# A hybrid recurrent trunk on one core: the projections' order of steps written out, and the mean of the layer norm handled by other engines

## What was changed

The order of the steps in the second part of the projections (tiles 23 to 30 in `PROJ_ORDER`) came from a rule that spread projection tiles among the `rw` steps; now it is a written list. Around the last tiles the old rule gave `28 rw 19 cv rw 20 rv 21 22 rw 29 30 rw`; the list has `28 rv 19 cv 20 rw 21 cv 22 rw 29 rv 30 rw`.

In the norm, ScalarE squares the mean straight from its PSUM bank, behind the load of the activation table; VectorE computes the variance first and copies the mean to `MN` behind it. Both banks are told apart by a semaphore of their own. VectorE's splits of the chunks for the next stage move from ahead of the wait for the inverse root to behind the second normalised tile. `rows`, where ScalarE does it within a norm, comes behind the inverse root. In the last norm GpSimd subtracts the mean from tiles 4 to 7, and VectorE from tiles 0 to 3.

```diff
--- before.py
+++ after.py
@@ -88,9 +88,7 @@
 
 LEVELS = (6, 6, 3)
 
-RW_PRE = (2, 2, 2, 2, 3, 3, 2, 2, 2)
-RW_TWICE = (3, 5, 7)
-CV_AT = (4, 9, 12, 15, 18)
+PROJ_MIXED = ("rw 23 24 rw 25 26 rw cv 11 12 rw 13 rv 14 cv 15 rw 16 17 cv 27 rw 28 rv 19 cv 20 rw 21 cv 22 rw 29 rv 30 rw").split()
 
 RW_INVERSE = 9 + 2 * (max(LEVELS) - 1)
 
@@ -194,12 +192,8 @@
     out = after([step for steps in tiles for step in steps], folds)
     steps, left = product(("down", L, 0), 0, in_gaps[0])
     out += steps
-    rest = [("proj", L, t) for t in PROJ_ORDER[NRW:]]
-    for k in CV_AT:
-        rest.insert(k, ("cv", L))
     out += after([("proj", L, t) for t in PROJ_ORDER[:NRW]], left)
-    out += spread([slot for k, w in enumerate(RW_PRE)
-                   for slot in ([(("rw", L), 1), (("rv", L), w - 1)] if k in RW_TWICE else [(("rw", L), w)])], rest)
+    out += [("proj", L, int(name)) if name.isdigit() else (name, L) for name in PROJ_MIXED]
     rw, gl, ml = [("rw", L)], [("gl", L)], [("ml", L)]
     first = ml + gl + [("cv", L)] + (ml + gl) * (GL_FIRST - 1) + ml * (ML_FIRST - GL_FIRST)
     together = spread([(rw[0], int(k > 1)) for k in range(RW_INVERSE)], first)
@@ -660,7 +654,7 @@
 
         half_bank, proj_bank = {}, {}
 
-        var_bank = {}
+        var_bank, mean_bank = {}, {}
         low_bank = {}
 
         def at(name, v):
@@ -2179,9 +2173,10 @@
                         bV.close()
                         means.append(bank)
                     pe.wait_ge(sem("z_ready"), (s + 1) * DT)
-                    mm(means[0][:, 0:TOK], con("mean1024", P), ZT[:, DT - 1], start=False, stop=True).then_inc(sem("bankV_full"), 1)
+                    mean_bank[s] = means[0]
+                    mm(means[0][:, 0:TOK], con("mean1024", P), ZT[:, DT - 1], start=False, stop=True).then_inc(sem("mean_full"), 1)
                     pe.wait_ge(sem("sq_ready"), (s + 1) * DT)
-                    mm(means[1][:, 0:TOK], con("mean1024", P), SQ[:, DT - 1], start=False, stop=True).then_inc(sem("bankV_full"), 1)
+                    mm(means[1][:, 0:TOK], con("mean1024", P), SQ[:, DT - 1], start=False, stop=True).then_inc(sem("mean_full"), 1)
 
                 pe.wait_ge(sem("c_ready"), 2)
                 mixers = {}
@@ -2302,10 +2297,12 @@
 
                 def norm(s):
                     nc.scalar.preload_act_table_set("natural_log_exp_and_others")
+                    act.wait_ge(sem("mean_full"), 2 * s + 1)
+                    A.do(activation(VR[:], mean_bank[s][:, 0:TOK], ACT.Square), sem("mean_squared"))
+                    act.wait_ge(sem("var_ready"), s + 1)
+                    rsqrt(A, VR[:], sem("sd_ready"))
                     if s in THREE:
                         rows(*THREE[s])
-                    act.wait_ge(sem("var_ready"), s + 1)
-                    rsqrt(A, VR[:], sem("sd_ready"))
                     modulate(s + 1 if s < 3 * DEPTH - 1 else None, s)
                     if s % 3 != 0 and s < 3 * DEPTH - 1:
                         nc.scalar.preload_act_table(ACT.Silu)
@@ -2450,6 +2447,8 @@
                     for t in range(DT + 1):
                         if t < DT and after is not None:
                             V.do(tt(ZT[:, t], ZT[:, t], VR[:], ALU.mult), sem("zn_ready"))
+                            if t == 1:
+                                split_to(n_next + LOCK - 1)
                         if s is not None and t >= 1:
                             u = t - 1
                             vec.wait_ge(sem("xm_prompt"), s * DT + u + 1)
@@ -2460,7 +2459,9 @@
                             V.do(tt(XL[:, u], XM[:, u], XH[:, u].bitcast(F32), ALU.subtract), sem("x_split"))
                             if after is None:
                                 split_to(min(t, LOCK - 1))
-                        if after is not None and t < DT - 1:
+                        if s is None and DT // 2 - 1 <= t < DT - 1:
+                            vec.wait_ge(sem("centered"), t + 2 - DT // 2)
+                        elif after is not None and t < DT - 1:
                             V.do(tt(ZT[:, t + 1], ZT[:, t + 1], MN[:], ALU.subtract))
                             V.settle()
 
@@ -2482,18 +2483,17 @@
                     split_to(m + LOCK - 1)
 
                 def norm(s):
-                    bank = fV.take()
-                    V.do(nc.vector.tensor_copy(MN[:], bank[:, 0:TOK]), sem("bankV_free"))
-                    V.settle()
-                    V.do(tt(VR[:], MN[:], MN[:], ALU.mult))
-                    V.settle()
-                    bank = fV.take()
-                    V.do(tt(VR[:], bank[:, 0:TOK], VR[:], ALU.subtract), sem("bankV_free"))
+                    mean = fV.take((sem("mean_full"), 2 * s + 1))
+                    bank = fV.take((sem("mean_full"), 2 * s + 2))
+                    vec.wait_ge(sem("mean_squared"), s + 1)
+                    V.do(tt(VR[:], bank[:, 0:TOK], VR[:], ALU.subtract))
                     V.settle()
                     V.do(ts(VR[:], VR[:], 0.0, LN_EPS / ALPHA ** 2, ALU.max, ALU.add), sem("var_ready"))
-                    V.do(tt(ZT[:, 0], ZT[:, 0], MN[:], ALU.subtract))
-
-                    split_to(n_next + LOCK - 1)
+                    V.do(nc.vector.tensor_copy(MN[:], mean[:, 0:TOK]), sem("bankV_free"))
+                    V.settle()
+                    V.mark(sem("mean_ready"))
+                    V.do(tt(ZT[:, 0], ZT[:, 0], MN[:], ALU.subtract), sem("bankV_free"))
+
                     vec.wait_ge(sem("sd_ready"), s + 1)
                     V.settle()
                     modulate(s + 1 if s < 3 * DEPTH - 1 else None, s)
@@ -2608,6 +2608,9 @@
                         if s % 3 == 1:
                             mix_pool(pool, G)
                         sums(s)
+                pool.wait_ge(sem("mean_ready"), 3 * DEPTH)
+                for t in range(DT // 2, DT):
+                    G.do(nc.gpsimd.tensor_tensor(ZT[:, t], ZT[:, t], MN[:], ALU.subtract), sem("centered"))
 
 
 # ---- launch: the host only lays data out (transposes, tiles, zero padding) --------------
```

## The program it belongs to

```python
def _layer(x, c, st, prm):
    mods = (jax.nn.silu(c) @ ada_w + ada_b).reshape(B, 3, 3, 1, D_MODEL)
    modulate = lambda t, i: t * (1.0 + mods[:, i, 1]) + mods[:, i, 0]
    def residual(t, i, out, w):
        return _layer_norm(ALPHA * t + w * (1.0 + mods[:, i, 2]) * out, ln_g[i], ln_b[i])
    x = residual(x, 0, _swiglu(modulate(x, 0), ffn_wg[0], ffn_wu[0], ffn_wd[0]), 0.5)
    proj = modulate(x, 1) @ w_in                      # D_MODEL 1024 -> 31 tiles of 128
    p_rw, p_gla, p_ml = _split(proj, [RW_PROJ, GLA_PROJ, ML_PROJ])
    o_rw, ... = _rwkv7_mix(p_rw, ...)
    o_gla, ... = _gla_mix(p_gla, ...)
    o_ml, ... = _mlstm_mix(p_ml, ...)                 # starts with a causal convolution
    x = residual(x, 1, jnp.concatenate([o_rw, o_gla, o_ml], -1) @ w_out, 1.0)
    x = residual(x, 2, _swiglu(modulate(x, 2), ffn_wg[1], ffn_wu[1], ffn_wd[1]), 0.5)

def _standardize(t, eps):
    mu = jnp.mean(t, -1, keepdims=True)
    var = jnp.mean(jnp.square(t - mu), -1, keepdims=True)
    return (t - mu) * lax.rsqrt(var + eps)
```

## Baseline

| | |
|---|---|
| median of 3 executions | 1681.97 us (1672.1 to 1684.19) |
| profiled execution, its own time | 1677.3 us |
| its span | 1675.5 us |
| TensorE matmuls | 1608.5 us busy, 96% |
| VectorE | 936.3 us busy, 56% |
| ScalarE | 667.0 us busy, 40% |
| GpSimd | 203.6 us busy, 12% |
| mean granted TensorE clock | 0.958 |

### Its profile

The page is one execution under the profiler, slowest core; times in us unless marked ns, Lnnn a source line. Parts: engine busy times, 40 slices in busy tenths (PEclk is TensorE's granted clock), DMA queues, the critical chain, the costliest instruction groups (busy, mean ns, idle before and its releaser), DMA issues. The chain is left out here.

```text
span 1675.5 us, 32875 instructions
## 1 busy us (share of the span) xinstructions
PE 1608.5 (96%) x14052; PEld 1480.5 (88%) x14052; DVE 936.3 (56%) x1605; ACT 667.0 (40%) x985; POOL 203.6 (12%) x271
## 2 busy tenths in 40 slices
PE   5999999999999999999999999999999999999997
PEld 2999998998767789999989999989877768899996
DVE  1544545586653775555474544466946456655544
ACT  2333334563323355333364333355532334543333
POOL 1000011100222330000110000210022242100011
PEclk9999999999997799999999999999989669999998
DMA  8765555533443174444755545654412116444441
GB/s 310 279 225 209 171 204 204 176 116 100 139 146 104 62 261 143 148 150 151 254 212 198 192 145 173 233 173 138 124 35 84 54 39 244 148 148 148 151 152 68
DMA packets 103864, 268.57 MB, mean 160 GB/s; under 512 B 39560, under 2 KB 42024, under 8 KB 103464
## 3 DMA queue, kind: packets, MB, share of 16 engines
q1 hardware_dynamic: 99304, 263.86, 46.3%
q10 hardware_dynamic: 4416, 2.62, 0.6%
HBM read 260.19 MB, written 6.26 MB: 159 GB/s over the span
## 5 line engine op out<-in xcount | busy, mean ns | idle before, releaser
L2410 DVE TENSOR_TENSOR wlo<-raw,whi 128x1024 fp32r<-128x1024 f32 x300 | 367.6, 1229 | 323.2 <-ACT whi L2261 320.9
L2261 ACT ACTIVATE whi<-raw 128x1024 fp32r<-128x1024 f32 x300 | 316.2, 1055 | 295.3 <-PE psV L2073 262.2
L2071 PE MATMUL psA<-XH,whi 128*128 128x320 f32 x1104 | 345.0, 313 | 7.9 <-DVE wlo L2410 7.5
L2073 PE MATMUL psA<-XH,wlo 128*128 128x320 f32 x1104 | 342.7, 310 | 0.0
L2072 PE MATMUL psA<-XL,whi 128*128 128x320 f32 x1104 | 342.6, 310 | 0.0
L2071 PE MATMUL psV<-XH,whi 128*128 128x320 f32 x848 | 267.1, 315 | 0.2
L2072 PE MATMUL psV<-XL,whi 128*128 128x320 f32 x848 | 263.8, 311 | 0.0
L2073 PE MATMUL psV<-XH,wlo 128*128 128x320 f32 x848 | 263.7, 311 | 0.0
L2071 PEld LDWEIGHTS psA<-XH,whi 128*128 128x128 f32 x1104 | 208.8, 189 | 10.8 <-issue 9.5
L2072 PEld LDWEIGHTS psA<-XL,whi 128*128 128x128 f32 x1104 | 208.7, 189 | 0.3
L2073 PEld LDWEIGHTS psA<-XH,wlo 128*128 128x128 f32 x1104 | 208.7, 189 | 0.0
(11 more groups left out here) (413 smaller groups left out, 2012.1 us busy)
## 6 DMA issues: line engine op xcount, KB each, us to landing
raw<-weights_dram SPq DMA_DIRECT2D x400, 512.0 KB, 3.4
own<-weights_dram SPq DMA_DIRECT2D x56, 512.0 KB, 5.9
in_xh<-weights_dram SPq DMA_DIRECT2D x6, 512.0 KB, 4.2
in_xl<-weights_dram SPq DMA_DIRECT2D x6, 512.0 KB, 5.0
raw<-weights_dram SPq DMA_DIRECT2D x6, 384.0 KB, 3.6
raw<-weights_dram SPq DMA_DIRECT2D x8, 256.0 KB, 3.8
in_hl<-weights_dram SPq DMA_DIRECT2D x4, 512.0 KB, 5.4
ZS<-st_rw_dram SPq DMA_DIRECT2D x2, 768.0 KB, 4.4
```

Source lines behind the costliest of these rows:

```text
L2071: mm(out, split_hi(n)[:, k], hi[:, kt], start=first, stop=False)
L2073: return mm(out, split_lo(n)[:, k], hi[:, kt], start=False, stop=last)
L2261: activation(split_hi(n), buffer(DENSE[n]), ACT.Copy).then_inc(hi_done, 1)
L2410: tt(split_lo(n), buffer(DENSE[n]), split_hi(n).bitcast(F32), ALU.subtract).then_inc(lo_done, 1)
```

## Expected

TensorE, busy almost the whole span, was taken to bound the kernel. Projections 7 us, earlier norms nothing and the last norm 0.6 gave 7.6 off 1682: 1674.5 us, between 1663 and 1684.

## Measured

Run time went up by 0.57%.

| | before | changed |
|---|---|---|
| median of 20 executions | 1675.62 us (1671.08 to 1686.78) | 1685.13 us (1676.69 to 1695.12) |
| ratio | | 1.0057, interval 1.0039 to 1.0074 |
| span of the profiled execution | 1675.5 us | 1680.6 us |
| mean granted clock in it | 0.958 | 0.957 |

By the two medians that is 9.5 us. The spans of the profiled pair differ by 5.1 us.

What follows compares the result with a forecast made beforehand.

Steps and rivals of the forecast that it cites:

- The new order of the projections closes a hole of 4.76 us a layer, 3.5 of it net.: Each layer's projections: TensorE's standing and low clock lose 4.76 us; the new order gains 3.5 net, 7 for both layers.
- The part that was to be given back ahead of the inverse: Behind the projections: bonus matmuls now follow tile 30, so some gain returns as short waits, leaving 3.5 us a layer.
- The norms before the last are covered by the conditioning matmuls.: All norms but the last: conditioning matmuls keep TensorE covered during the norm, so no time was put against them.
- The last norm gains 0.6 us.: Last norm: 0.5 us lost by the square behind the table load, 1.1 gained with GpSimd; net 0.6 gained.
- The first half: Last norm: ScalarE's square comes behind the table load, moving the first multiply from 1665.6 to about 1666.1; 0.5 us lost.
- The second half: Last norm: GpSimd's four subtractions take 0.48 us each off VectorE; ScalarE then paces, 4 times 0.28, 1.1 us gained.
- The strongest way to the other side: Delayed recurrence steps make the inverse wait beyond the closed gap; longer norm chains lower TensorE's clock: 5 us a layer, 1692 us.

## Review

### Why the prediction was wrong

The main cause: the change moved VectorE's `wlo` split behind the second normalised tile. That subtraction, which makes the low half of a weight chunk, is the last reader of a buffer that the twelfth chunk of the conditioning product is loaded into. In the trace of the changed kernel it starts 5.66 us behind the norm's last square of the sums instead of 2.98, the load is issued that much later, and TensorE stands still for 3.54, 3.40 and 3.76 us at three norms where it had stood for 0.64, 0.66 and 1.33. This part put alone into the kernel before made it 10.7 us slower (ratio 1.0064, 1.0039 to 1.0088), and taken alone out of the changed kernel it brought the time back to that of before (0.9994, 0.9966 to 1.0021, against 1.0057 with it). With it placed directly behind the variance, the three stops were 0.69, 0.80 and 0.80 us and the time 0.9964 of before (0.9931 to 0.9996).

Forecast were 7.6 us less than the 1681.97 that the kernel before then had as its median of three, given as 1674.5 us (the difference is 1674.4). Measured are 1685.13 against a median of 20 of 1675.62: 9.5 us more, where 7.6 less were forecast. Step by step:

- *The new order of the projections closes a hole of 4.76 us a layer, 3.5 of it net.* Right in mechanism, and about right in size. The list alone made the kernel 9 us faster (0.9946, 0.9916 to 0.9976: 4 to 14 us), where 7 were forecast. In the trace the last projection result came 5.1 and 5.3 us earlier in the two layers, but six recurrence matmuls had moved behind it and a wait of 0.64 us was new; counted to the first matmul behind them, 2.99 and 3.23 us were gained. The part that was to be given back ahead of the inverse is there.
- *The norms before the last are covered by the conditioning matmuls.* This is the step that failed: the term was put at nothing. The conditioning matmuls need weights, the weights need a free buffer, and what frees it was one of the instructions that the change moved. In place of being covered, TensorE reached the next product's first tile 3.34, 2.74 and 2.87 us later at the three norms, 8.95 in all. The old trace had a wait of 0.64 us for that load already, so the last chunk had nothing to spare; the forecast did not ask what released it. At the norm behind layer 0's mixers, where TensorE waited for a normalised tile, that tile's product came 8.01 us behind the square instead of 6.95. Either the later split or the longer chain alone gives most of that (7.82 and 7.97).
- *The last norm gains 0.6 us.* It lost 1.43 (13.68 us from the last square to the end before, 15.11 after). The first half was right: the square behind the 1.28 us table load was to cost 0.5, and with GpSimd left out the tail took 14.26, 0.58 over before. The second half, 1.1 us gained by GpSimd's four subtractions, left out a cost. The later tiles did come faster: ScalarE's operations from the third tile to the eighth took 1.55 us less than without GpSimd. But while GpSimd worked, VectorE's operations beside it took 0.96 to 1.20 us instead of 0.48, so the third tile came 2.38 us later. Together GpSimd cost 0.85 (15.11 less 14.26). The Trainium skill, page "SBUF — State Buffer", section "Who interferes with whom", says that a `tensor_tensor` with both inputs in SBUF contends with GpSimd's reads; the trace agrees, with those numbers.
- *The strongest way to the other side* named a longer norm chain with a falling clock, beside an inverse that waits. The inverse waited 0.64 us. The chain is a second cause in the traces: the variance comes 0.53 us later and the mean's copy another 0.6, so with the new chain alone the next tile came 1.35, 1.33 and 0.52 us later at the three norms. The time of that kernel, 1.0028 of before (0.9993 to 1.0063), leaves open whether that is more than nothing. The delays of the two causes do not add: with the later split alone the subtraction started at 5.85 us behind the square, with both at 5.66.

The clock added to the stops of the changed kernel. Behind the 3.40 us stop of the second of the three norms the granted clock was 0.72 in the 4 us from 862, and from the next tile's first matmul to the next norm's last square it took 239.18 us instead of 237.63: 1.55 us on top of the stop. The Trainium skill, page "TensorE: Matmul & The Clock Gate", section "What's actually happening", says that the throttled state is the default and that activity releases it; the trace agrees, full clock before the stop and, at the first of the three norms, 0.57 in the 4 us behind it.

For the profiled pair the account is this: 8.95 us for the three later tiles, 1.55 for the clock, 1.06 at the norm behind layer 0's mixers and 1.43 in the last norm, less 3.13 and 2.63 gained in the projections, give 7.2 us. The spans differ by 5.1; the other stages, which took 2.1 us less in this execution of the changed kernel, are not explained. The medians differ by 9.5 (6.5 to 12.4 by the interval), and the 7.2 lie within that. One pair cannot settle more: executions of one kernel lie up to 18 us apart. The stage behind layer 0's projections, 200 us long, had a granted clock between 0.82 and 0.91 in the profiled executions of these kernels and took 193 to 206 us in them; whether the change shifts that clock was not tried.

### What to carry to other kernels

Before an instruction is moved, list what it releases and not only what it makes: here a subtraction whose own result could come later still held the buffer of a load that TensorE needed next. A wait of half a microsecond for a DMA can be a sign that the load's release is on the path: here 2.68 us ahead of it became 2.90, 2.74 and 2.43 us more of waiting. Before elementwise work on two operands in SBUF is shared out to GpSimd, look at what VectorE does in the same moments: here sharing took 1.55 us off the later tiles and put 2.38 on the first ones.

### What the runs showed of the hardware

- Four GpSimd subtractions of 128x320 f32 took 4.05 us, and VectorE's four operations beside them 1.20, 0.96, 1.14 and 1.03 us against 0.48 to 0.49 alone. It acts in the other direction too: beside a 1.32 us `wlo` subtraction, GpSimd's 128x64 multiply took 1.28 us where most of its others take 0.29 to 0.32 (the changed kernel; no run shows GpSimd's 128x320 subtraction by itself):

```profile
292.62 1.32 DVE L2407 TENSOR_TENSOR wlo<-raw,whi 128x1024 fp32r<-128x1024 f32 x1
292.74 0.60 ACT L2279 ACTIVATE SQ<-ZT,MODS 128x256 f32<-128x256 f32 x1 [0.25 <-DVE ZT L2449]
292.82 1.28 POOL L2594 TENSOR_TENSOR mtmp<-ZT,MODS 128x64 f32<-128x64 f32 x1
```

- The clock behind a short stop was not the same each time. In the changed kernel with VectorE's splits moved back ahead of the wait for the inverse root, a stop of 1.80 us was followed by 0.71 over 4 us, and one of 2.21 us in the same execution by 1.00:

```profile
294.00:298.00 4.00, 3.49 (x21) 3.08 (x22) 3.83 (x10) 2.29 (x4) 1.52 (x4) 0.71 0.70 246
...
860.00:864.00 4.00, 3.85 (x30) 3.44 (x31) 3.86 (x10) 2.68 (x6) 1.86 (x6) 1.00 0.92 319
```
